# Expert tiles of 64 + 64 rows from two experts, with two matmuls of 64 columns in place of one of 128

## The chip, the cores and the metric

The kernel runs on one core of one Trainium2 chip. The metric is the device time of one launch in microseconds. The kernel before was run three times; the median is 3267.53 us, the lowest 3266.27 and the highest 3268.45.

## What is computed

Two layers work on x with 1024 tokens and 1024 channels. Each layer has a mixer (four branches: forgetting attention, retention, a gated recurrence, attention to memory tokens; gates; an output projection; a layer norm) and then a mixture of experts with a second layer norm. The change touches the mixture of experts:

```python
N_EXPERTS, N_GROUPS, EXPERTS_PER_GROUP, TOP_K, D_EXPERT = 16, 4, 4, 2, 512

def grouped_moe(x, w_router, b_router, w_e_in, w_e_out):
    ...
    probs = jax.nn.softmax((xt @ w_router + b_router).astype(jnp.float32), axis=-1)
    grouped = probs.reshape(T, N_GROUPS, EXPERTS_PER_GROUP)
    g_sel = jnp.argmax(jnp.max(grouped, axis=-1), axis=-1)
    in_group = jnp.take_along_axis(grouped, g_sel[:, None, None], axis=1)[:, 0]
    top_p, top_i = lax.top_k(in_group, TOP_K)
    ...
    h = lax.ragged_dot(xs, w_e_in, group_sizes)
    h_gate, h_up = jnp.split(h, 2, axis=-1)
    y = lax.ragged_dot(jax.nn.silu(h_gate) * h_up, w_e_out, group_sizes)
    ...
```

Every token goes to two experts of one group of four, so 2048 rows in all are spread over 16 experts. For each expert, w_e_in is 1024 x 1024 (4 MB in f32) and w_e_out is 512 x 1024 (2 MB). The reference's router, evaluated on the reference's inputs, gives these rows per expert:

```
layer 1: 126 123 120 139 103 113 134 118 134 143 130 163 132 115 131 124
layer 2: 133 130 113 130 106 122 125 125 133 127 106 158 148 119 136 137
```

## The kernel before

The program is written by hand for each engine, in one block per engine, and nothing reorders it: each queue runs in the order of the text, and semaphores tie the queues together. A loop over the two layers holds everything.

Precision is bought by splitting. A f32 matrix goes to a high f16 part (scaled and rounded by ScalarE) and a low f16 part (the rest, made by VectorE in `low_part`, L959), and a product is three f16 matmuls: high x high, high x low, low x high.

**Before the expert loop** the router runs (L1260 to L1322), and then VectorE works out for each of the 2048 (token, expert) pairs which tile and which row of it the pair gets (L1325 to L1375). A tile holds 128 rows of one expert, so an expert with n rows has ceil(n/128) tiles, at least one. Two small matmuls turn the places into a list of source rows (L1387) and weights (L1427) per tile. A table `tab` in SBUF holds, for each tile, the expert and the number of weight loads so far; it is written at L1394 to L1417. The engines read it with `value_load` (a register is filled from SBUF; L383 in `loads`).

**The expert loop** runs over the tiles. TensorE's order in one step is (L1914 to L1919): `first_product(i + 1)`, `transpose_rows(i + 2)`, `second_product(i)`, `transpose_hidden(i + 1)`. The first product (L1884) has 8 chunks k of 128 channels, six matmuls each; the stationary operand is the 128 transposed rows of the tile, and the moving one is 512 columns of the expert's matrix. The second (L1903) has 4 chunks of six. Each chunk waits for the low part of its piece of the matrix (`ei_lo`, `eo_lo`) and then releases it (`wei_used`, `weo_used`).

ScalarE's order in one step (`act_step`, L865): read the table three times; if the next tile has a new expert, `ei_high` (8 chunks, L837); `store_rows` (L863, the weighted result to YROW); `hidden_high` (L852); if this tile has a new expert, `eo_high` (4 chunks, L843); `silu` of the next tile (L856); `row_high` of the one after (L848). VectorE's order (L1464 to L1472) is the same pattern: three table reads, `ei_low`, `hidden_low`, `eo_low`, `hidden` (L1453), `row_low`. All the low parts stand at L959.

SyncE loads the f32 matrices in chunks of 512 KB: w_e_in into WEI (the OT buffer), w_e_out into WEO (half of the RA buffer). A chunk is loaded when the low part of its predecessor is made. GpSimd gathers the rows of tile i + 2 from DRAM (L563) and adds the results of tile i - 1 to y_sum (L578).

## Time and profile before

| | us |
|---|---|
| median of three runs | 3267.53 |
| the profiled execution, first to last instruction (span) | 3261.6 |
| expert loop, layer 1, first L1884 to the end of the last L1903 | 1164.6 to 1596.5 |
| expert loop, layer 2 | 2782.2 to 3206.8 |
| TensorE busy | 2936.3 (90% of the span) |
| VectorE busy | 1544.9 (47%) |
| ScalarE busy | 1141.0 (35%) |

The profile holds one execution; its only time is its span, and the median of the runs lies 5.9 us above that, with what lies outside the first and last instruction. The page gives busy time for each engine, the span in slices with TensorE's granted clock, DMA queues, the chain of work that ended last, and the costliest groups of instructions. A busy time is the union of the instructions' times, so that matmuls that overlap are not counted twice, while the mean of one is its own duration. A row such as "L1884 PE MATMUL PA<-XT,RA 128*128 128x512 f16" names the line, the engine, the operation, the buffers, the array's rows*columns in use and the shape of the moving operand. "[0.98 <-issue]" behind a timeline row is idle time of the engine before it, and what ended it.

### The profile page before, as it was taken

The page shows a single profiled execution, that of the slowest core. Times are in us where ns is not written, and L with a number is a line of the kernel's source. Part 1 is how long each engine was busy: PE and PEld are TensorE (multiplying, and loading weights), DVE is VectorE, ACT ScalarE, POOL GpSimd, SP SyncE. Part 2 cuts the span into 40 slices and gives each one's busy share as a digit, 9 for nine tenths or more (in the row PEclk, how much of TensorE's full clock was granted, in tenths as well). Part 3 has the DMA queues.
Part 4 walks back from the last instruction along what each step waited for, and adds up shares of the span by engine and source line. Part 5 has one row for each costly group of instructions (what it writes and reads, how often), then busy time and mean ns, then how long its engine had stood idle before and what let it go on. Part 6 is the DMA issues. An engine that isn't in the chain of part 4 may idle for free.

```text
span 3261.6 us, 47086 instructions
## 1 busy us (share of the span) xinstructions
PE 2936.3 (90%) x15578; PEld 1590.7 (49%) x15579; DVE 1544.9 (47%) x2575; ACT 1141.0 (35%) x1781; POOL 352.2 (11%) x272
## 2 busy tenths in 40 slices
PE   6899898999998779999678998989999986899994
PEld 4556654555444434444344566545544444444442
DVE  3233455344344477646533334543443444477665
ACT  3223413222222246546432234032222321366563
POOL 0000000000002312222310000000000022122223
PEclk9989989999999889999778898999999997999996
DMA  6100101111114368977721001011111143599974
GB/s 241 65 1 1 52 1 33 49 42 40 49 58 165 136 239 304 330 241 228 231 100 65 1 1 52 1 49 33 49 49 49 59 168 117 192 334 333 343 245 142
DMA packets 150901, 398.60 MB, mean 122 GB/s; under 512 B 13700, under 2 KB 58928, under 8 KB 149904
## 3 DMA queue, kind: packets, MB, share of 16 engines
q1 hardware_dynamic: 133104, 327.65, 27.4%
q0 software_dynamic: 14816, 54.12, 6.8%
q10 hardware_dynamic: 2816, 14.68, 1.2%
q8 instruction: 98, 1.61, 0.2%
q14 instruction: 67, 0.55, 0.1%
HBM read 343.97 MB, written 56.63 MB: 123 GB/s over the span
## 4 chain that ended last, share of the span: by engine, by line
PE 68%; issue 11%; DVE 5%; DMA 3%; PEld 3%; ACT 3%; DVEq 2%; POOLq 2%; POOL 2%; SPq 1%; PEldq 0%; ACTq 0%
PE PA L1884 13%; PE PA L1528 10%; PE PA L1529 10%; PE PA L1530 10%; PE PB L1903 6%; PE PC L1509 3%; PE PB L1530 2%; PE PB L1528 2%; PE PB L1529 2%; POOLq L559 2%; DMA RA<-x_rows,BR 2%; PE PB L1622 1%; PE PD L1649 1%; POOL RC L560 1%; PEld PA L1528 1%
## 5 line engine op out<-in xcount | busy, mean ns | idle before, releaser
L1884 PE MATMUL PA<-XT,RA 128*128 128x512 f16 x2304 | 512.0, 383 | 11.2 <-DVE RA L959 6.3
L1528 PE MATMUL PA<-XT,W 128*128 128x512 f16 x1216 | 462.6, 380 | 6.2 <-DVE W L959 5.5
L1529 PE MATMUL PA<-XT,W 128*128 128x512 f16 x1216 | 462.4, 380 | 0.0
L1530 PE MATMUL PA<-XT,W 128*128 128x512 f16 x1216 | 462.3, 380 | 0.0
L1884 PEld LDWEIGHTS PA<-XT,RA 128*128 128x128 f16 x2304 | 226.5, 99 | 279.4 <-issue 16.3
L959 DVE SCALAR_TENSOR_TENSOR XT<-OT,XT 128x1024 f16<-128x1024 f32 x256 | 294.9, 1220 | 49.1 <-ACT XT L837 47.5
L959 DVE SCALAR_TENSOR_TENSOR W<-W 128x512 f16<-128x512 f32 (+2 forms) x320 | 199.4, 661 | 169.6 <-ACT W L644 157.4
L1903 PE MATMUL PB<-W,WK 128*128 128x512 f16 x1152 | 262.6, 385 | 6.6 <-DVE W L959 4.4
L763 ACT ACTIVATE WK<-PA,bT 128x512 f32<-128x512 f32 x128 | 88.0, 687 | 494.4 <-PE PA L1530 494.1
L837 ACT ACTIVATE XT<-OT 128x1024 f16<-128x1024 f32 x240 | 230.7, 1044 | 43.3 <-issue 43.3
L1528 PE MATMUL PA<-W,XT 128*128 128x512 f16 (+1 forms) x640 | 233.9, 366 | 13.0 <-DVE W L959 12.1
L1529 PE MATMUL PA<-W,XT 128*128 128x512 f16 (+1 forms) x640 | 233.2, 364 | 0.0
L1530 PE MATMUL PA<-W,XT 128*128 128x512 f16 (+1 forms) x640 | 232.7, 364 | 0.0
L1164 DVE SCALAR_TENSOR_TENSOR MKV<-WK,PB 128x512 f32<-128x512 f32 x96 | 66.1, 688 | 338.0 <-PE PB L1530 338.0
L644 ACT ACTIVATE W<-W 128x512 f16<-128x512 f32 (+2 forms) x320 | 181.6, 603 | 117.0 <-DVE W L959 65.3
L1528 PEld LDWEIGHTS PA<-XT,W 128*128 128x128 f16 x1216 | 120.6, 99 | 146.2 <-issue 9.6
L1530 PEld LDWEIGHTS PA<-XT,W 128*128 128x128 f16 x1216 | 119.3, 98 | 144.4 <-issue 1.7
L1529 PEld LDWEIGHTS PA<-XT,W 128*128 128x128 f16 x1216 | 119.2, 98 | 136.1 <-issue 1.7
L551 POOL TENSOR_TENSOR st<-st,CO 128x4 f32<-128x4 f32 x16 | 16.2, 1013 | 1532.3 <-DVE st L1213 1532.3
L1903 PEld LDWEIGHTS PB<-W,WK 128*128 128x128 f16 x1152 | 114.1, 99 | 136.9 <-issue 10.6
L687 ACT ACTIVATE WK<-WK,nm 128x128 f32<-128x128 f32 (+7 forms) x64 | 49.7, 776 | 302.7 <-DVE nm L1037 302.7
L959 DVE SCALAR_TENSOR_TENSOR W<-RA,W 128x1024 f16<-128x1024 f32 x128 | 148.1, 1220 | 4.8 <-ACT W L843 4.8
(327 smaller groups left out, 4156.5 us busy)
## 6 DMA issues: line engine op xcount, KB each, us to landing
OT<-in_w_e_in_dram SPq DMA_DIRECT2D x256, 512.0 KB
RA<-in_w_e_out_dram SPq DMA_DIRECT2D x128, 512.0 KB
W<-in_w_in_dram SPq DMA_DIRECT2D x104, 512.0 KB, 4.5
W<-in_w_branch_dram SPq DMA_DIRECT2D x32, 256.0 KB, 4.8
W<-in_w_out_dram SPq DMA_DIRECT2D x16, 512.0 KB, 5.3
x_rows<-RC SPq DMA_DIRECT2D x16, 512.0 KB, 5.1
y_sum<-RC SPq DMA_DIRECT2D x16, 512.0 KB, 5.8
OT<-y_sum SPq DMA_DIRECT2D x16, 512.0 KB, 4.4
```

The source lines that it names most:

```text
L559: pool.drain()
L644: nc.scalar.activation(WS[slot][:, k, 0, 0:n], W[slot][:, k + SPARE, 0:n], ACT.Copy, scale=SW).then_inc(w_hi, 1)
L763: nc.scalar.activation(TH[g % 2], PA[:, g % 2, :], ACT.Tanh, bias=bT[:, 6 + n * KD + d:7 + n * KD + d], scale=0.5 * UN).then_inc(g_sig, 1)
L837: nc.scalar.activation(EIS[:, 0, k, :], WEI[:, k, :], ACT.Copy, scale=SW).then_inc(ei_hi, 1)
L959: return stt(dst, src, scale, high, ALU.mult, ALU.subtract)
L1164: stt(acc if place == 0 else ups, TH[g % 2], 1.0, up, ALU.add, ALU.mult).then_inc(g_mul, 1)
L1509: q = nc.tensor.transpose(flat(dst)[:, k * P:(k + 1) * P], src[:, k * P:(k + 1) * P], ident)
L1528: mm(dst, lhs(0), rhs(0), start=first, stop=False)
L1529: mm(dst, lhs(0), rhs(1), start=False, stop=False)
L1530: return mm(dst, lhs(1), rhs(0), start=False, stop=last)
L1884: q = mm(PA[:, half, :], ROWS[:, a, k * P:(k + 1) * P], EIS[:, b, k, half * HALF:(half + 1) * HALF], start=k == 0 and a + b == 0, stop=k = ...
L1903: q = mm(PB[:, half, :], HIDS[:, a, k * P:(k + 1) * P], EOS[:, b, k, half * HALF:(half + 1) * HALF], start=k == 0 and a + b == 0, stop=k = ...
```

## The change

A tile now has two halves of 64 rows. The groups of experts 0 and 2 (experts 0 to 3 and 8 to 11) are the left side, groups 1 and 3 the right side. Each side lays its own experts end to end in units of 64 rows; step i takes unit i of the left side in its first 64 rows and unit i of the right side in its last 64. An expert's unit count is ceil(n/64), at least one, and the number of steps is the larger of the two sides' sums. The table now holds two experts per step.

- **TensorE.** Every matmul of the two products becomes two: 64 stationary columns each, into PSUM partitions 0 to 63 with the left expert's matrix as the moving operand, and 64 to 127 with the right one's. Transposes are as before.
- **SBUF.** `EIS` and `EOS` (the split matrices) exist once per side: the right side's w_e_in goes to RC, where X1 of all tiles stood (X1 now has two buffers, and GpSimd waits for the store of tile t - 2 before it writes tile t). `STAGE[s]` is one 4 MB landing buffer per side, for w_e_in and w_e_out alike. The loads are 1 MB each. The second half of the next w_e_in is loaded as the present one has been converted, w_e_out takes the first half, and the first half of the next w_e_in can only be loaded when w_e_out has been converted (`eo_lo`).
- **ScalarE and VectorE.** One expert is converted with the same instructions as before, so all 16 take as many. In one step the order is: left w_e_in, right w_e_in, (`store_rows` on ScalarE,) the hidden rows, left w_e_out, right w_e_out, and w_e_in of a side that has a new expert twice in a row. Every one of these six places has its own table reads: 14 in one step, where there were 3.
- **Before the loop.** The first w_e_in of the right side is converted as well: three chunks inside the layer norm, three behind it, and two between the selection and the ranks. So are w_e_out of both sides. The table of places is for 40 steps instead of 32, and the part of the table that counted loads is gone.

```diff
-TILES = 2 * T // P + E
+SIDE = E // 2
+HP = P // 2
+TILES = 2 * T // HP + SIDE
...
-        WEI = OT[:, :].rearrange("p (c t) -> p c t", c=8)
-        WEO = RA[:, 0:4 * T].rearrange("p (k n) -> p k n", k=KF)
...
+        STAGE = [t[:, :].rearrange("p (c t) -> p c t", c=8) for t in (OT, RA)]
+        EIS = [t[:, :].bitcast(F16).rearrange("p (k s n) -> p k s n", s=2, k=KD) for t in (XT, RC)]
+        EOS = [W[i][:, 0:8, :].rearrange("p k n -> p (k n)").bitcast(F16).rearrange("p (k s n) -> p k s n", s=2, k=KF)
+               for i in (1, 0)]
...
+                with sp.Fori(1, last + 1) as i:
+                    old = [expert(sp, i - 1, s) for s in range(2)]
+                    new = [expert(sp, i, s) for s in range(2)]
+                    for s in range(2):
+                        with sp.If(old[s] < new[s]):
+                            for q in range(2):
+                                sp.wait_ge(ei_lo[s], (c0 + new[s]) * KD + (2 * q + 2))
+                                sp.sem_inc(passed, 1)
+                                load_out(s, q, number(new[s], s))
+                    for s in range(2):
+                        with sp.If(old[s] < new[s]):
+                            with sp.If(new[s] < SIDE - 1):
+                                here = number(expert(sp, i, s, SIDE - 2) + 1, s)
+                                for q in (2, 3):
+                                    sp.wait_ge(ei_lo[s], (c0 + new[s]) * KD + (2 * q + 2))
+                                    sp.sem_inc(passed, 1)
+                                    load_in(s, q, here, STAGE[s])
+                                for q in range(2):
+                                    sp.wait_ge(eo_lo[s], (c0 + new[s]) * KF + (2 * q + 2))
+                                    sp.sem_inc(passed, 1)
+                                    load_in(s, q, here, STAGE[s])
...
+                def in_low(i):
+
+                    for s in range(2):
+                        old, now, new = expert(v, i - 1, s), expert(v, i, s), expert(v, i + 1, s)
+                        with v.If(2 * now < old + new):
+                            ei_low(s, c0 + new)
...
                 with v.Fori(1, last) as i:
-                    c0, c1, c2 = loads(v, i - 1), loads(v, i), loads(v, i + 1)
-                    with v.If(c1 < c2):
-                        ei_low(c1)
+                    in_low(i)
                     hidden_low(i)
-                    with v.If(c0 < c1):
-                        eo_low(c0)
+                    out_low(i)
+                    in_after_out_low(i)
                     hidden(i + 1)
                     row_low(i + 2)
...
-                        pe.wait_ge(ei_lo, c * KD + (k + 1))
+                        for s in range(2):
+                            pe.wait_ge(ei_lo[s], c[s] * KD + (k + 1))
                         for a, b in ((0, 0), (0, 1), (1, 0)):
                             for half in range(2):
-                                q = mm(PA[:, half, :], ROWS[:, a, k * P:(k + 1) * P],
-                                       EIS[:, b, k, half * HALF:(half + 1) * HALF],
-                                       start=k == 0 and a + b == 0, stop=k == KD - 1 and a == 1)
+                                for s in range(2):
+                                    q = mm(PA[s * HP:(s + 1) * HP, half, :], ROWS[:, a, k * P + s * HP:k * P + (s + 1) * HP],
+                                           EIS[s][:, k, b, half * HALF:(half + 1) * HALF],
+                                           start=k == 0 and a + b == 0, stop=k == KD - 1 and a == 1, skip_group_check=True)
                         q.then_inc(wei_used, 1)
```

ScalarE's step follows VectorE's, and `second_product` changes as `first_product` does.

**TensorE, top of the expert loop.** Of the kernel before, the first two chunks of `first_product` (L383 are the reads of the table, L1881 the wait for a chunk's low part):

```order
4234 L383 TENSOR_LOAD tab
4235 L383 ISA x3
4236 L383 TENSOR_LOAD tab
4237 L383 ISA x2
4238 L1879 ISA
4239 L1881 ISA
4240 L1884 MATMUL PA<-XT,RA 128x512 x6
4241 L1881 REGISTER_ALU
4242 L1884 MATMUL PA<-XT,RA 128x512 x6
```

The same place in the changed kernel, the first half of chunk 0 (XT holds the left side's matrix, RC the right side's, W the rows):

```order
4329 L1986 ISA
4330 L1989 ISA x2
4331 L1993 MATMUL PA<-XT,W 64x512
4332 L1993 MATMUL PA<-RC,W 64x512
4333 L1993 MATMUL PA<-XT,W 64x512
4334 L1993 MATMUL PA<-RC,W 64x512
4335 L1993 MATMUL PA<-XT,W 64x512
4336 L1993 MATMUL PA<-RC,W 64x512
```

Six matmuls of a chunk become twelve, left and right in turn, behind a wait for the chunk of both sides.

**VectorE, top of the expert loop.** Before, between `row_low` of the step before and the first chunk of a new w_e_in (L959 are low parts):

```order
1395 L1464 ISA
1396 L383 TENSOR_LOAD tab
1397 L383 ISA x3
1398 L383 TENSOR_LOAD tab
1399 L383 ISA x3
1400 L383 TENSOR_LOAD tab
1401 L383 ISA x2
1402 L1466 COMPARE_AND_BRANCH
1403 L1435 ISA
1404 L959 SCALAR_TENSOR_TENSOR XT<-OT,XT 128x1024
```

In the changed kernel (low parts stand at L1027, the reads at L382), between the last chunk of the left side's w_e_in and the first of the right side's:

```order
1442 L1027 SCALAR_TENSOR_TENSOR XT<-OT,XT 128x1024
1443 L1531 UNCONDITIONAL_BRANCH
1444 L382 ISA
1445 L382 TENSOR_LOAD tab
1446 L382 ISA x3
1447 L382 TENSOR_LOAD tab
1448 L382 ISA x3
1449 L382 TENSOR_LOAD tab
1450 L382 ISA x2
1451 L1531 ISA
1452 L1531 COMPARE_AND_BRANCH
1453 L1518 ISA
```

The right side's first chunk stands behind all eight of the left side's and behind three more reads.

## Rows read from the trace of the kernel before

**Rows 1.** The page: busy time of each engine, share of the span, instructions.
```profile
PE 2936.3 (90%) x15578; PEld 1590.7 (49%) x15579; DVE 1544.9 (47%) x2575; ACT 1141.0 (35%) x1781; POOL 352.2 (11%) x272
```
**Rows 2.** Timeline of TensorE, layer 2: start, duration, engine, line, idle before.
```profile
2798.84 10.53 PE L1884 MATMUL PA<-XT,RA 128*128 128x512 f16 x48 [1.35 <-DVE RA L959]
2809.20 1.04 PE L1509 MATMUL PC<-CO,RA 128*128 128x128 f32 x8
2810.08 5.34 PE L1903 MATMUL PB<-W,WK 128*128 128x512 f16 x24
2815.26 0.60 PE L1892 MATMUL PD<-CO,WK 128*128 128x128 f32 x4
2815.69 10.52 PE L1884 MATMUL PA<-XT,RA 128*128 128x512 f16 x48
```
**Rows 3.** Groups of instructions: busy us, mean ns of one, idle before and releaser.
```profile
L863 ACT ACTIVATE WK<-PB,BR 128x1024 f32<-128x1024 f32 x48 | 52.9, 1103 | 107.0 <-DMA y_sum<-WK,BR 56.9 <-PE PB L1903 50.0
L1884 PEld LDWEIGHTS PA<-XT,RA 128*128 128x128 f16 x2304 | 226.5, 99 | 279.4 <-issue 16.3 <-DVE XT L959 6.6
```
**Rows 4.** Timeline of VectorE, then ScalarE, while a w_e_in is converted.
```profile
2811.34 1.23 DVE L959 SCALAR_TENSOR_TENSOR RA<-PC,RA 128x1024 f16<-128x1024 f32 x1 [0.61 <-ACT RA L848]
2813.83 9.17 DVE L959 SCALAR_TENSOR_TENSOR XT<-OT,XT 128x1024 f16<-128x1024 f32 x8 [1.27 <-ACT XT L837]
2822.92 0.68 DVE L959 SCALAR_TENSOR_TENSOR WK<-PD,WK 128x512 f16<-128x512 f32 x1
...
2812.28 7.69 ACT L837 ACTIVATE XT<-OT 128x1024 f16<-128x1024 f32 x8 [0.98 <-issue]
```
**Rows 5.** Timeline of VectorE one step later, while w_e_out is converted.
```profile
2835.07 4.63 DVE L959 SCALAR_TENSOR_TENSOR W<-RA,W 128x1024 f16<-128x1024 f32 x4 [0.25 <-ACT W L843]
```
**Rows 6.** Timeline of TensorE after idle time: loop start, and a late gather.
```profile
2782.24 13.17 PE L1884 MATMUL PA<-XT,RA 128*128 128x512 f16 x48 [2.45 <-DVE RA L959]
...
2946.92 1.09 PE L1509 MATMUL PC<-CO,RA 128*128 128x128 f32 x8 [2.47 <-DMA RA<-x_rows,BR]
2947.84 7.03 PE L1903 MATMUL PB<-W,WK 128*128 128x512 f16 x24
```
**Rows 7.** The reads of the table, L383: duration ns min/median/max, first and last start.
```profile
L383 ACTq TENSOR_LOAD <-tab x140: 271/281/1243, 1178.5 to 3198.3; - x140
L383 DVEq TENSOR_LOAD <-tab x140: 298/306/1349, 1179.6 to 3199.8; - x140
```
**Rows 8.** DMA issues of the page: KB each, us from issue to landing.
```profile
W<-in_w_in_dram SPq DMA_DIRECT2D x104, 512.0 KB, 4.5
```
**Rows 9.** Timeline of TensorE in retention: full-width, half-row and half-column matmuls.
```profile
434.37 1.00 PE L1706 MATMUL PB<-RA,WK 128*128 128x64 f32 x8
435.30 0.66 PE L1710 MATMUL PB<-rstate,WK 64*128 64x64 f32 x8
435.89 0.45 PE L1715 MATMUL PD<-RA,WK 128*64 128x64 f32 x8
436.28 0.66 PE L1689 MATMUL PC<-CO,WK 128*128 128x128 f32 x4
```
**Rows 10.** Groups of VectorE, 2755 to 2783 us, ahead of the loop.
```profile
L1389 DVE TENSOR_TENSOR BR<-BR,WK 128x512 f16<-128x512 f16 x3 | 2.1, 689 | 0.1
L1410 DVE TENSOR_TENSOR WK<-WK 128x512 f32<-128x512 f32 x1 | 0.7, 692 | 0.1
L1328 DVE COPY WK<-PD 128x128 f32<-128x128 f32 x1 | 0.3, 292 | 0.5 <-PE PD L1851 0.5
```
**Rows 11.** Windows: length, busy us of each engine, clock, DMA share, GB/s.
```profile
1164.00:1597.00 433.00, 414.13 (x2016) 203.58 (x2016) 271.80 (x257) 247.62 (x277) 96.88 (x91) 0.98 0.81 274
2782.00:3207.00 425.00, 412.72 (x2016) 202.62 (x2016) 271.28 (x257) 246.86 (x276) 90.16 (x91) 0.99 0.81 280
2927.00:3090.00 163.00, 155.27 (x760) 75.87 (x759) 121.57 (x115) 109.11 (x121) 35.52 (x36) 0.99 0.96 344
```

**Rows 12.** Timeline of TensorE, first and last first product of each loop, the last second product.
```profile
1164.58 13.05 PE L1884 MATMUL PA<-XT,RA 128*128 128x512 f16 x48 [2.46 <-DVE RA L959]
...
1568.05 10.52 PE L1884 MATMUL PA<-XT,RA 128*128 128x512 f16 x48
...
1589.44 7.04 PE L1903 MATMUL PB<-W,WK 128*128 128x512 f16 x24 [4.38 <-DVE W L959]
...
3180.53 10.52 PE L1884 MATMUL PA<-XT,RA 128*128 128x512 f16 x48
...
3199.80 7.04 PE L1903 MATMUL PB<-W,WK 128*128 128x512 f16 x24 [2.25 <-DVE WK L959]
```

More of the change, by code:

```diff
@@ new lines, in in_low, with in_after_out_low @@
+                def in_low(i):
+                    for s in range(2):
+                        old, now, new = expert(v, i - 1, s), expert(v, i, s), expert(v, i + 1, s)
+                        with v.If(2 * now < old + new):
+                            ei_low(s, c0 + new)
+                def in_after_out_low(i):
+                    for s in range(2):
+                        old, new = expert(v, i - 1, s), expert(v, i + 1, s)
+                        with v.If(old + 1 < new):
+                            ei_low(s, c0 + new)
@@ new lines, in eo_low, with out_low @@
+                def eo_low(s, c):
+                    for k in range(KF):
+                        v.wait_ge(eo_hi[s], c * KF + (k + 1))
+                        low_part(EOS[s][:, k, 1, :], STAGE[s][:, k, :], SW, EOS[s][:, k, 0, :]).then_inc(eo_lo[s], 1)
+                def out_low(i):
+                    for s in range(2):
+                        old, new = expert(v, i - 1, s), expert(v, i, s)
+                        with v.If(old < new):
+                            eo_low(s, c0 + new)
@@ L1473, in _ @@
                 hidden_low(last)
-                c0, c1 = loads(v, before_last), loads(v, last)
-                with v.If(c0 < c1):
-                    eo_low(c0)
+                out_low(last)
                 for t in range(NT + 3):
@@ L1893, in transpose_hidden, with second_product @@
                     q.then_inc(hid_tr, 1)
-                def second_product(i, c):
+                def second_product(i):
+                    c = [c0 + expert(pe, i, s) for s in range(2)]
                     pe.wait_ge(hid_lo, g0 + i + 1)
@@ L1965, in constants @@
     put("ones", np.ones((P, P)))
-    put("thr", np.tile(np.where(np.arange(8) == 0, -1, np.arange(8) * P), (P, 1)))
+    put("thr", np.tile(np.where(np.arange(16) == 0, -1, np.arange(16) * HP), (P, 1)))
+    put("side", np.tile(np.arange(E) // SIDE * FAR * HP, (P, 1)))
     put("iota128", np.tile(i, (P, 1)))
```

374 lines of the change are left out of this document (208 added, 166 removed).

## Prediction

> **What bounds the kernel now.** I read the page first. TensorE is busy for 90% of the span [rows 1]; see there that no other engine reaches half. Next come the windows over the two expert loops [rows 11]: TensorE is busy for 414 of 433 us and 413 of 425 us at a clock of 0.98 and 0.99 of full speed, VectorE for 272 and 271. So an expert step is TensorE's. The timeline of one step shows it whole [rows 2]: the first products start at 2798.84 and 2815.69, 16.85 us apart, and nothing waits in between. Of that, 72 matmuls are 10.36 + 5.18 us (0.216 each), and the rest is twelve transposes. The two windows have a third message: 274 and 280 GB/s on average, but 344 GB/s at a DMA share of 0.96 where experts of one tile follow each other. The loads have little left there, and they are part of what follows.
>
> **Fewer steps.** The loop runs 48 times in all, as `store_rows` shows [rows 3]; the counts per expert, rounded up to 128, give 24 + 24. Rounded up to 64 they give, in layer 1, 21 units on the left (starts 0 2 4 6 9 12 15 18) and 19 on the right (0 2 4 7 9 12 14 17); in layer 2, 21 on the left (0 3 6 8 11 14 16 18) and 19 on the right (0 2 4 6 8 11 13 16). The larger sum counts: 42 steps, six fewer. If a step costs what it does now, that is 6 x 16.85 = **-101 us**.
>
> **Do the two halves run side by side?** Each step has 144 matmuls of 512 columns. Retention already has matmuls into half the columns with all 128 rows: L1715. Eight of them take 0.39 us from 435.89 to the next group, 49 ns each with a weight load each, while eight at full width take 0.93 us [rows 9]. Full-width and half-width ones stream the same 64 f32 columns, so at 49 ns, with a change of shape inside the 0.39 us, the halves must overlap in pairs. I take 0.216 us for a pair of 512 columns; TensorE's 15.5 us for a step's products stay.
>
> **Changes of shape.** A step goes from transposes at full width to half-width products and back twice, four changes. The retention rows bound one: 0.39 us hold four pairs and a change, and two changes cannot cost more than that together, so 0 to 0.2 us each. I take 0.12, about 0.5 us in each of the some 28 steps in which TensorE does not wait anyway: **+14 us** (0 to 34). The Trainium skill, "TensorEngine Tiling (Array Packing)", Tiling Modes, Key Properties, says that changing the tiling mode drains TensorE, whereas changing the tile does not. The rows agree in so far as the group ends later than four pairs need, and by that rule alone the term would not be zero.
>
> **Both sides start an expert together.** This is the largest cost. Before, with the first product at T = 2798.84, VectorE's first low part of a new w_e_in starts at 2813.83, T + 15.0, and eight take 9.17 us, 1.136 from start to start [rows 4]. TensorE wants chunk 0 at T + 16.85, so one expert fits with 0.6 us to spare, and TensorE uses a chunk in 1.30 us, slower than VectorE makes it. With two, the right side's chunk 0 stands behind eight left ones: it is ready at 15.0 + 8 x 1.136 + 1.22 = T + 25.3, which is 8.4 us late. After idle time TensorE is slow: 2.47 us of idle time made the next 24 matmuls last 7.03 in place of 5.34, and a loop's first product takes 13.17 in place of 10.5 [rows 6]. I take 2.0 for that. Starts coincide at 2, 4, 9 and 12 in layer 1 and at 6, 8, 11 and 16 in layer 2: 8 x 10.4 = **+83 us**. Bounds: 8 x 8.4 = 67 if the clock holds, 8 x 11 = 88.
>
> **Only the right side starts one** (7, 14, 17 and 2, 4, 13). Its conversion stands behind three more table reads. Between the start of `row_low` at 2811.34 and the first low part at 2813.83, VectorE got 1.23 us of work and three reads [rows 4]; with 0.3 us for a read alone [rows 7] and its register work I put one at 0.76, three at 2.3, less the 0.6 to spare: 6 x 1.7 = **+10 us**. The bound below is zero, if the reads pass under `row_low`.
>
> **The shared landing buffer.** The first half of the next w_e_in is loaded only when the present w_e_out is converted. Before, the four low parts of w_e_out start at 2835.07, 19.4 us after the first product at 2815.69 [rows 2, 5]. With both sides and two more reads the last is made at 19.4 + 1.5 + 8 x 1.136 = T + 30. A load of 512 KB lands after 4.5 us [rows 8], one of 1 MB after some 6, at T + 36. If the expert has two units, ScalarE wants it at 16.85 + 13.4 = T + 30.3 (it began at 2812.28, 13.4 after its first product). Where only the right side goes on (step 14 of layer 1, 13 of layer 2) nothing covers this: 6 us late and 2 to 4 in waiting for all of it and in clock, 10 each, **+20 us**. Where both go on (4; 8 and 16) the left side's conversion hides most.
>
> **Table reads on a full VectorE.** In a loop, VectorE has 176 low parts of matrices (200 us), 21 times 2.6 us for rows and hidden values, and 20 x 14 reads of 0.76 us (213 us). TensorE needs 21 x 16.85 = 354 us. The 255 us of work fit, all of it at 468 us does not: what counts is how many reads pass under a running instruction. Those behind a conversion can. After a double w_e_out, though, four more reads hold up `hidden` and `row_low` of the next step, and the next conversion starts late. I count 1 to 4 us in some eight steps next to coinciding starts, **+20 us**, between 0 and 130.
>
> **Before the loop.** Two of the right side's chunks are put between selection and ranks, where VectorE idles for 0.5 us [rows 10]: 2 x 1.136 - 0.5 = 1.8. Five operations of 16 x 32 elements at 0.69 become 16 x 40, 0.17 more each, and some small ones come in; four operations like L1410 at 0.69 go, two grow. With a first gather that shares the DMA with 6 MB of weights I take 3 us per layer, **+6 us** (0 to 10). The other six chunks lie in the layer norm, where VectorE waits for TensorE and GpSimd.
>
> **What goes away.** From the first to the last first product the loops now have 403.5 - 23 x 16.85 = 15.9 and 398.3 - 387.6 = 10.7 us over that [rows 6, 12], part of it late low parts where experts of one tile follow each other, and layer 1's second step; no expert has one unit now. Late gathers [rows 6] stay. **-8 us** (0 to -24).
>
> **Sum:** -101 + 14 + 83 + 10 + 20 + 20 + 6 - 8 = +44 us. The profiled span is 3261.6, so 3306; the median lies 5.9 above it: 3267.5 + 44 = **3311.5, predicted 3312 us**, 1.3% slower.
>
> **The rivals.**
>
> *It gets faster:* the reads pass under running work, the loads land in time, a change of shape costs nothing, and only the double starts are left: -101 + 83 + 6 - 8 = -20, 3247 us. For it speaks that at 13.3 us of work VectorE has room in a mean step; against it, that in the only place where the trace shows reads ahead of a conversion they cost 1.27 us of idle time. It decides at 44 us of hidden cost. Chance 0.17.
>
> *VectorE becomes the bound:* no read overlaps. 468 + 15 us for the ends in place of some 428: +55 a loop, +116 in all with the start, 3384 us. Against it: the read's 0.3 us fell inside `row_low`'s 1.23. Chance 0.12.
>
> *The halves do not run side by side,* the change does not do what it says: 15.5 us more per step, 42 x 32.4 = 1361 in place of 48 x 16.85 = 809, +552 us with the double starts hidden, some 3818 us. L1715's 49 ns speak against it. Chance 0.03.
>
> *Weight loads are exposed:* a load lasts 99 ns [rows 3], and 42 x 72 of them in the open would be +299 us beside the +44, 3611 us. Now they are hidden: 0.216 us per matmul with a load of 0.099 each. The Trainium skill, "TensorE: Matmul & The Clock Gate", Part 3, What overlaps and what doesn't, says that a weight load overlaps a running matmul only when the row group differs, and both halves here use all rows. By that rule the loads would show now as well; the rows disagree, so the chance is 0.02.
>
> *No difference:* half of the 44 us of hidden cost is there and half is not, so that the sum falls within 0.2%. Chance 0.06.
>
> **How the numbers follow.** My forecast has 0.60 with a range of its own of 3280 to 3350, from the bounds of the terms above. To leave out no more than 2 in 10, the range takes in half of the faster case and most of VectorE's: **3250 to 3372 us**; what is left out is the other half of the faster case (0.08), the two cases of TensorE (0.05) and a tail of VectorE's. About 0.2%, 6.5 us, is what a measurement of this kernel tells from no change. Faster: 0.17. The same: the 0.06 and 0.02 from the edges of its neighbours, 0.08. Slower: 0.75.
>
> **What would show each step right or wrong.** `store_rows` 42 times and 144 matmuls per step. In a step in which no expert starts, first products 17.0 to 17.5 us apart: 32 would mean no overlap, 24 exposed loads. Before steps 2, 4, 9, 12 and 6, 8, 11, 16, idle time of TensorE of 8 us or more that a low part of the right side ends, and next to it a dip of the granted clock. Waits of 1 to 2 us before 7, 17 and 2, 4, and up to 10 before 14 and 13, the latter with ScalarE waiting for a w_e_in transfer. Reads of the table that stand in VectorE's idle time rather than under an instruction. The prediction is wrong if these waits are short or sit elsewhere: if the sum of TensorE's idle time in the loops is below 60 us, the kernel is faster than before; if VectorE has no idle time in them at all, the reads bind it.

## The result, and the profile after

The changed kernel takes 3308.53 us (median of four runs, 3307.14 to 3309.41), the kernel before 3266.9 on the same chip: ratio 1.0133, 95% interval 1.0119 to 1.0147. It is 1.3% slower. The profiled span is 3306.2 us, 44.6 more than before.

The page answers [rows 1]: TensorE works 65 us less, and the kernel takes longer. The groups of instructions answer [rows 3]: 42 steps, half-width matmuls, and 115 us of idle time in front of the first product that the right side's (RC's) low part ends.

```profile
PE 2871.1 (87%) x18098; PEld 1583.8 (48%) x18099; DVE 1546.1 (47%) x2553; ACT 1124.9 (34%) x1757; POOL 335.8 (10%) x248
```
```profile
L1993 PE MATMUL PA<-XT,W 128*64 128x512 f16 x2016 | 471.9, 397 | 125.6 <-DVE RC L1027 114.9 <-DVE W L1027 8.2 <-issue 2.4
...
L1993 PEld LDWEIGHTS PA<-XT,W 128*64 128x64 f16 x2016 | 227.6, 115 | 351.4 <-DVE RC L1027 118.7 <-issue 49.4
...
L916 ACT ACTIVATE WK<-PB,BR 128x1024 f32<-128x1024 f32 x42 | 46.4, 1105 | 105.8 <-PE PB L2015 98.7 <-DMA y_sum<-WK,BR 7.1
```

The windows over the loops answer [rows 11]. TensorE has 380 and 384 us of work in them, for 414 and 413 before, but the loops have become longer, and the clock fell from 0.98 and 0.99 to 0.93 and 0.91 (columns as there):

```profile
1168.00:1612.00 444.00, 379.98 (x3276) 199.44 (x3276) 254.85 (x239) 227.98 (x252) 81.39 (x79) 0.93 0.71 238
2784.00:3246.00 462.00, 383.94 (x3282) 202.60 (x3284) 265.46 (x262) 229.74 (x254) 86.57 (x81) 0.91 0.71 237
```

The second window begins ahead of the loop, whose first product starts at 2799.51. The timeline of TensorE in a step that waits for nothing answers [rows 2]: the first products start at 3207.48 and 3224.87, 17.39 us apart, left and right halves start together, and pairs follow each other as full-width ones did. The halves do run side by side.

```profile
3207.48 0.40 PE L1993 MATMUL PA<-XT,W 128*64 128x512 f16 x1
3207.48 0.40 PE L1993 MATMUL PA<-RC,W 128*64 128x512 f16 x1
...
3217.96 1.09 PE L1615 MATMUL PC<-CO,MKV 128*128 128x128 f32 x8
3218.98 5.37 PE L2015 MATMUL PB<-W,WK 128*64 128x512 f16 x48
3224.28 0.66 PE L2001 MATMUL PD<-CO,WK 128*128 128x128 f32 x4
3224.87 0.40 PE L1993 MATMUL PA<-XT,W 128*64 128x512 f16 x1
```

And a coinciding start, step 2 of layer 1, whose step before began at T = 1183.82, on VectorE and then TensorE; it answers [rows 4, 6]. The left side's eight low parts start at T + 15.3, the right side's stand right behind them, and TensorE waits 8.24 us for the first and then runs at the lower of its two clock levels for a while (granted clock 0.50 from 1209.6 to 1212, pairs 0.42 us apart in place of 0.216):

```profile
1199.16 9.17 DVE L1027 SCALAR_TENSOR_TENSOR XT<-OT,XT 128x1024 f16<-128x1024 f32 x8 [1.45 <-ACT XT L888]
1208.25 4.62 DVE L1027 SCALAR_TENSOR_TENSOR RC<-RA,RC 128x1024 f16<-128x1024 f32 x4
```
```profile
1209.52 0.64 PE L1993 MATMUL PA<-XT,W 128*64 128x512 f16 x1 [8.24 <-DVE RC L1027]
1209.53 0.63 PE L1993 MATMUL PA<-RC,W 128*64 128x512 f16 x1
1209.95 0.63 PE L1993 MATMUL PA<-XT,W 128*64 128x512 f16 x1
```

ScalarE ahead of step 14 of layer 1, where only the right side starts an expert: it waits 13.11 us for w_e_in, and TensorE then 10.01 us for VectorE.

```profile
1451.35 1.02 ACT L901 ACTIVATE W<-PC 128x1024 f16<-128x1024 f32 x1 [0.42 <-PE PC L1615]
1465.49 2.00 ACT L888 ACTIVATE RC<-RA 128x1024 f16<-128x1024 f32 x2 [13.11 <-DMA RA<-in_w_e_in_dram]
```

**The 44.6 us by terms.** From first product to first product I took each step apart: what it lasts when nothing waits, TensorE's idle time in it, and the time lost where pairs are 0.42 us apart. From the first to the last first product the two loops last 415.8 and 425.4 us, before 403.5 and 398.3.

| term | predicted | in the trace |
|---|---|---|
| six steps fewer, 16.85 each | -101 | -101 |
| changes of width: 40 intervals x 0.54 | +14 | +22 |
| eight coinciding starts: 81 idle, 16 clock | +83 | +97 |
| right side alone (7, 17; 2, 4; the +10 was for six starts, with 14 and 13) | +10 | +19 |
| steps 14 and 13 (landing buffer): 20.6 idle, 4.1 clock | +20 | +25 |
| reads on a full VectorE | +20 | in the rows above |
| idle time and slow clock in the other steps, 33 us before and 11 after | -8 | -22 |
| outside the loops | +6 | +5 |
| sum | +44 | +45 |

The first loop's first product starts at 1168.17, 3.6 us later than before. The longest wait stands before step 16 of layer 2. It is 15.92 us, and 16.69 with 0.76 us in front of the transposes ahead of it:

```profile
3152.92 0.64 PE L1993 MATMUL PA<-XT,W 128*64 128x512 f16 x1 [15.92 <-DVE RC L1027]
```

### The profile page after: what moved, and what is told of

The parts are those of the page before. It is cut to its first block, busy times and chain, and to the rows that moved or that the text cites. A ratio compares the mean times of both kernels' runs of the same rounds, so it can differ in the third digit from the quotient of the medians.

```text
span 3306.2 us, 55209 instructions
## 1 busy us (share of the span) xinstructions
PE 2871.1 (87%) x18098; PEld 1583.8 (48%) x18099; DVE 1546.1 (47%) x2553; ACT 1124.9 (34%) x1757; POOL 335.8 (10%) x248
## 4 chain that ended last, share of the span: by engine, by line
PE 60%; issue 11%; DVE 7%; DMA 6%; DVEq 4%; ACT 4%; PEld 3%; POOL 2%; SPq 2%; ACTq 1%; POOLq 1%; PEldq 0%
PE PA L1634 10%; PE PA L1635 10%; PE PA L1636 10%; PE PA L1993 9%; PE PB L2015 3%; PE PC L1615 2%; DVEq L382 2%; DMA RA<-in_w_e_in_dram 2%; DVE W L1027 2%; PE PB L1636 2%; PE PB L1634 2%; PE PB L1635 2%; PE PB L1728 1%; POOL RC L597 1%; PE PD L1755 1%
## 5 line engine op out<-in xcount | busy, mean ns | idle before, releaser
L1993 PE MATMUL PA<-XT,W 128*64 128x512 f16 x2016 | 471.9, 397 | 125.6 <-DVE RC L1027 114.9
L1993 PE MATMUL PA<-RC,W 128*64 128x512 f16 x2016 | 471.9, 397 | 0.0
L1993 PEld LDWEIGHTS PA<-XT,W 128*64 128x64 f16 x2016 | 227.6, 115 | 351.4 <-DVE RC L1027 118.7
L1027 DVE SCALAR_TENSOR_TENSOR W<-W 128x512 f16<-128x512 f32 (+2 forms) x320 | 199.5, 661 | 173.2 <-ACT W L679 160.3
L2015 PE MATMUL PB<-W,WK 128*64 128x512 f16 x2016 | 227.3, 382 | 5.8 <-DVE WK L1027 4.4
L1993 PEld LDWEIGHTS PA<-RC,W 128*64 128x64 f16 x2016 | 227.4, 115 | 0.0
L583 POOL TENSOR_TENSOR st<-st,CO 128x4 f32<-128x4 f32 x16 | 16.2, 1013 | 1534.5 <-DVE st L1281 1534.5
L2015 PEld LDWEIGHTS PB<-W,WK 128*64 128x64 f16 x2016 | 111.7, 110 | 108.6 <-issue 13.9
L1027 DVE SCALAR_TENSOR_TENSOR XT<-OT,XT 128x1024 f16<-128x1024 f32 x128 | 148.0, 1220 | 24.0 <-ACT XT L888 24.0
```

The lines of the kernel that those rows point to most:

```text
L1027: return stt(dst, src, scale, high, ALU.mult, ALU.subtract)
L1993: q = mm(PA[s * HP:(s + 1) * HP, half, :], ROWS[:, a, k * P + s * HP:k * P + (s + 1) * HP], EIS[s][:, k, b, half * HALF:(half + 1) * HALF] ...
L2015: q = mm(PB[s * HP:(s + 1) * HP, half, :], HIDS[:, a, k * P + s * HP:k * P + (s + 1) * HP], EOS[s][:, k, b, half * HALF:(half + 1) * HALF] ...
```

## The experiments

Each ratio is to the kernel before on the same chip, with its 95% interval; 0.001 is 3.3 us. The changed kernel has 1.0133. Three kernels leave out part of a matrix; layer 2's router then sees other values and its steps may differ, so the reading of those is from layer 1.

**1. The halves alone.** Of the kernel before, in both products:

```diff
-q = mm(PA[:, half, :], ROWS[:, a, k * P:(k + 1) * P], EIS[:, b, k, ...], ...)
+for s in range(2):
+    q = mm(PA[s * 64:s * 64 + 64, half, :], ROWS[:, a, k * P + s * 64:k * P + s * 64 + 64], EIS[:, b, k, ...], ...)
```

> The kernel before, with one edit: every matmul of both expert products is two of 64 stationary columns (PSUM partitions 0 to 63 and 64 to 127), both with the same expert's matrix. Steps, conversions, table reads and loads stay as they were. In the changed kernel a step that waits for nothing takes 17.39 us in place of 16.85. Theory: the 0.54 us is the four changes between full and half width, so it is here too: unwaited steps 17.39 us apart, in some 40 of 48 steps, +22 us (3289; 3284 to 3293). Rival: the 0.54 us comes from two matrices and two waits per chunk: steps stay at 16.85 and the time at 3267. Rival: halves with the same moving operand do not run side by side: 72 x 0.216 more per step, some 4010.

Measured: 1.0044 (1.0028 to 1.0061), +14 us. TensorE's timeline, two first products that wait for nothing:

```profile
3178.60 0.41 PE L1885 MATMUL PA<-XT,RA 128*64 128x512 f16 x2
...
3195.99 0.41 PE L1885 MATMUL PA<-XT,RA 128*64 128x512 f16 x2
```

17.39 us, to the hundredth what a step of the changed kernel takes. So the 0.54 us belongs neither to the second matrix nor to the second wait. That it is a price of the four changes of width, 0.135 each, and not of each pair, shows in the step above against [rows 2]: the first product, with 48 pairs, grew from 10.36 to 10.48 us, and the second, with 24, from 5.18 to 5.30; each of the two groups of transposes grew by 0.14 to 0.16 as well. The time went up by 14 us and not by 46 x 0.54 = 25. Some waits are shorter here: the late gather behind the first product of step 12 of layer 1, 4.63 us before, is 2.09.

**2. Six reads at the head.**

```diff
-old, now, new = expert(v, i - 1, s), expert(v, i, s), expert(v, i + 1, s)   # in in_low, and so in out_low, in_after_out_low
+R = [[expert(v, i + d, s) for d in (-1, 0, 1)] for s in range(2)]           # once, ahead of in_low; ScalarE too
```

> The changed kernel, with each of the six table values of a step read once, at its head, on ScalarE and VectorE, in place of 14 reads. Before the left side's conversion all six now stand where three stood; before the right side's none where three stood. Theory (the reads cost time on a full VectorE, 20 us of the sum): 8 reads fewer per step, 0.76 us each where nothing runs beside them; in the eight coinciding steps the right side's first low part does not move (six reads ahead of it either way), so the gain is in eo_low, hidden and row_low and the conversion start after them: -8 to -20 us, 3289 to 3301. Rival (VectorE bound by reads): 21 x 8 x 0.76 = 128 us per loop would show as -100 or more. Rival (all hidden): 3308, within 3 us.

Measured: 1.0181 (1.0164 to 1.0198): 16 us slower than the changed kernel, with fewer than half of its reads. None of my three cases. VectorE ahead of a start of the left side alone (step 6, layer 1), first of the changed kernel, then here, where TensorE waits behind it:

```profile
1290.82 9.18 DVE L1027 SCALAR_TENSOR_TENSOR XT<-OT,XT 128x1024 f16<-128x1024 f32 x8 [1.35 <-ACT XT L888]
```
```profile
1297.19 6.90 DVE L1033 SCALAR_TENSOR_TENSOR XT<-OT,XT 128x1024 f16<-128x1024 f32 x6 [3.77 <-ACT XT L892]
1298.56 0.40 PE L2000 MATMUL PA<-XT,W 128*64 128x512 f16 x1 [1.56 <-DVE XT L1033]
```

Three more reads stand ahead of the first conversion on ScalarE and on VectorE. TensorE waits 1.3 to 2.1 us before each of the six left-only starts, and before none of them in the changed kernel. ScalarE's own idle time ahead of this conversion went from 1.58 to 3.45 us, 0.6 per read, and VectorE waits for ScalarE, so this run does not price VectorE's reads. Where a read stands counts here, and not their number alone. But the left-only starts are some 10 of the 16 us: late gathers of rows came in too, with waits of 4.15, 3.13 and 3.97 us before transposes of the rows where the changed kernel has none. Why they are late is not shown.

**3. All of VectorE's reads twice.**

```diff
+if eng in twice:                     # VectorE
+    eng.value_load(tab[0:1, bass.ds(2 * i + s, 1)], ...)
 return eng.value_load(tab[0:1, bass.ds(2 * i + s, 1)], ...)
```

> The changed kernel, with every table read of VectorE done twice, 28 per step. Theory: each coinciding step has six more reads ahead of the right side's first low part, 6 x 0.76 = 4.5 us, eight times, and steps in which one side starts 3 to 6 more, 1 to 4 us in six places: +36 to +70 us, 3345 to 3380. Rival (reads hidden): within 5 us of 3308.

Measured: 1.0544 (1.0526 to 1.0562), 134 us more than the changed kernel, twice the theory's upper end. VectorE and TensorE at step 4 of layer 1, where the changed kernel has 1.39 us of idle time ahead of the conversion and 10.02 before the first product:

```profile
1253.27 9.17 DVE L1032 SCALAR_TENSOR_TENSOR XT<-OT,XT 128x1024 f16<-128x1024 f32 x8 [3.21 <-ACT XT L892]
...
1263.63 0.64 PE L1998 MATMUL PA<-XT,W 128*64 128x512 f16 x1 [13.91 <-DVE RC L1032]
```

VectorE's idle time grew by 1.82 us for three more reads, 0.61 each. Waits before second products (0.5 to 4.2 us) come in as well, and the clock falls more often. At 14 reads the kernel stands where further ones are exposed; most of the first 14 were not, as run 9 shows.

**4. The second conversion in coinciding starts, cut.** Where both sides start, the left one's chunks are converted in 64 of 1024 columns:

```diff
+with v.If(2 * n0 < o0 + e0):
+    with v.If(2 * n1 < o1 + e1):
+        ei_low(0, c0 + e0, range(KD), 64)
+        ei_low(1, c0 + e1)
```

> The changed kernel; where both sides start an expert in one step, the left side's w_e_in is converted in its first 64 columns only, on ScalarE and VectorE (the rest of that conversion is left out; the result is another one). Nothing else is cut: reads and loads stay, w_e_out is converted in full. Theory (the second side's conversion stands behind the first's, 8.4 to 10 us of idle time and 2 of clock, eight times): the eight waits of 8 to 10 us go to 0 to 2 us, what remains is late transfers; -70 to -95 us, 3213 to 3238. Rival (transfers, not the conversion, are late in these steps): the waits shrink by less than half, above 3265.

Measured: 1.0039 (1.0025 to 1.0052), 3275 us, -31 us: not half of the theory, and in the region of the rival. By layer 1, the rival's reason does not hold for most of them: three of the four waits fell (8.24 to 2.60, 9.68 to 1.91, 8.16 to 2.90), but the one before step 4 rose from 10.02 to 12.32. TensorE at step 2 and 4, then ScalarE ahead of step 4:

```profile
1202.47 0.40 PE L2005 MATMUL PA<-XT,W 128*64 128x512 f16 x1 [2.60 <-DVE RC L1033]
...
1249.64 0.63 PE L2005 MATMUL PA<-XT,W 128*64 128x512 f16 x1 [12.32 <-DVE RC L1033]
```
```profile
1247.27 2.00 ACT L888 ACTIVATE RC<-RA 128x1024 f16<-128x1024 f32 x2 [7.90 <-DMA RA<-in_w_e_in_dram]
```

So there the transfer was late too. The edit also had a flaw: its branches needed all six values at the head, which cost the single starts 2 us each, as in run 2. Both were to be taken out before the price of a coinciding start could be read; runs 5 to 10 do that.

**5. Small transfers.** In the loop the loads bring 256 of 1024 columns.

```diff
-load_in(s, q, here, STAGE[s])
+load_in(s, q, here, STAGE[s], 256)    # and load_out
```

> The changed kernel; inside the expert loop the loads of w_e_in and w_e_out bring only the first 256 of 1024 columns (what the matrices would hold further right is left out; the result is another one). Order, waits and all work of the engines stay. Theory (late transfers are a cost of their own beside the conversions): the 10 us before step 14 of layer 1 and step 13 of layer 2 go to below 2, the waits over 8 us before steps 4 (layer 1) and 16 (layer 2) shrink to 8; -35 to -55 us against the changed kernel, ratio to the kernel before 0.996 to 1.003. Rival (my sum's 20 us for it): -20, ratio 1.007. Rival (the conversions alone set the waits): within 5 us, ratio 1.013.

Measured: 1.0019 (1.0009 to 1.0029), -37 us, as the theory had it. The waits before steps 4 and 14 of layer 1, 10.02 and 10.01 in the changed kernel:

```profile
1253.37 0.64 PE L1993 MATMUL PA<-XT,W 128*64 128x512 f16 x1 [8.53 <-DVE RC L1027]
...
1458.59 0.40 PE L1993 MATMUL PA<-XT,W 128*64 128x512 f16 x1 [1.93 <-DVE RC L1027]
```

All four coinciding starts of that layer are now 8.25 to 8.79: that is the conversion alone, next to the 8.4 predicted. The wait before step 17 fell too, from 5.51 to 1.94, while the one before step 7 did not (3.67).

**6. The landing halves the other way.**

```diff
-STAGE[s][:, 2 * q:2 * q + 2, :]          # w_e_out
+STAGE[s][:, 4 + 2 * q:6 + 2 * q, :]
 # SyncE: first half of the next w_e_in, then w_e_out, then, after eo_lo, the second half of w_e_in
```

> The changed kernel with the halves of the landing buffer used the other way: the first half of the next w_e_in (chunks 0 to 3) is loaded as soon as the present one's chunks 0 to 3 are converted; w_e_out lands in the other half, and the second half of w_e_in (chunks 4 to 7, wanted some 4 to 5 us later) is what waits for w_e_out. Nothing else changes. Theory (a w_e_in chunk 0 that lands late costs its lateness, and the lateness can be hidden behind the first four chunks): the waits before 14 and 13 fall from 10 to 2 or less, as with small loads; -20 to -40 us, ratio 1.001 to 1.007. Rival: w_e_out, now issued some 7 us later, turns into the late one: no gain or slower, ratio 1.012 to 1.020.

Measured: 1.0175 (1.0158 to 1.0192), 14 us slower. Both theories were right in part. The wait before step 14 is 1.99 us in place of 10.01. But where the other side had started an expert one step earlier, w_e_out came late: the right side's in step 7 of layer 1, ScalarE below, and the left side's in steps 15 of layer 1 and 14 of layer 2. TensorE waited 5.12, 7.06 and 7.05 us before the second product:

```profile
1329.67 0.59 ACT L907 ACTIVATE WK<-PD 128x512 f16<-128x512 f32 x1
1343.34 2.00 ACT L897 ACTIVATE W<-RA 128x1024 f16<-128x1024 f32 x2 [13.08 <-DMA RA<-in_w_e_out_dram]
```

By the edit's order, SyncE first waits for the other side's w_e_out to be converted, and then issues 2 MB of this side's w_e_in ahead of it. That the order of the queue was at fault, and not the use of the buffer, is what run 10 tests.

**7. All reads behind the hidden rows.** Eight reads stand behind `hidden_low`, and `in_low` of the next step is the end of the loop's body, with no read ahead of it.

```diff
+hidden_low(i)
+R = read_all(v, i, (-1, 0, 1, 2))
+out_low(i, R)
 ...
+in_low(i + 1, [r[1:] for r in R])
```

> The changed kernel with all table reads of a step (now eight, for four steps on two sides) in one place, behind the hidden rows' conversion, where VectorE waits for TensorE in most steps; the w_e_in conversions of the next step move to the end of the loop body, with no read ahead of or between them. Conversions and their order stay. Theory (the reads that cost are those in front of w_e_in conversions: six reads at the head instead of three made left-only starts 1.6 to 1.9 us late, 0.6 each): the right side's first low part comes 6 x 0.6 = 3.6 us earlier in each of the eight coinciding steps, single right starts 3 us earlier: -30 to -50 us, ratio 0.998 to 1.004. Rival (where a read stands makes no difference, only the count: 8 against 14, and 6 gave +16): within 10 us of the changed kernel. Rival (late transfers take what the reads give back): -15 us, ratio 1.009.

Measured: 1.0179 (1.0162 to 1.0196), 15 us slower, on the other side of zero from the theory and its last rival. The reads ahead of the single starts are gone (no wait before step 7, 3.09 in the changed kernel; 11.08 remain before step 14, for its transfer), but w_e_out was late by 1.3 to 2.8 us nearly each time. ScalarE in step 3 of layer 1, eight reads in 4.01 us:

```profile
1229.89 0.59 ACT L909 ACTIVATE WK<-PD 128x512 f16<-128x512 f32 x1
1234.49 3.90 ACT L899 ACTIVATE W<-OT 128x1024 f16<-128x1024 f32 x4 [4.01 <-issue]
```

So eight reads are not free behind the hidden rows either: TensorE waits for both conversions, of w_e_in and of w_e_out.

**8. Both, and the left side early.** Runs 6 and 7 together, and in front of `hidden(i + 1)`, if both sides start at step i + 2, `ei_high` and `ei_low` of the left side.

> Both of the former (landing halves the other way, reads in one place), and where both sides start an expert in one step the left side's w_e_in is converted half a step earlier, ahead of the hidden product and the rows, behind TensorE's use of the old matrix chunk by chunk. Theory (the coinciding starts cost 97 us because 16 conversions start only at T + 15): the left one ends before T + 15, so the right one stands there alone and the eight waits of 8 to 10 us fall to 0 to 4; with the transfers and reads -90 to -130 us, ratio 0.974 to 0.986, faster than the kernel before. Rival (VectorE has no room: hidden product and rows come late instead): -40 us, ratio 1.001.

Measured: 1.0119 (1.0102 to 1.0136), 5 us less than the changed kernel, which the two intervals do not tell apart; neither theory. The early conversion does what it should where nothing else is late (TensorE before step 2 of layer 1, below: 0.80 us in place of 8.24), but w_e_out is late as in run 6 (waits up to 8.66 us), and in five of the eight the left side's conversion, now ahead of the hidden product, holds that up by 5 to 8 us.

```profile
1201.31 0.40 PE L2017 MATMUL PA<-XT,W 128*64 128x512 f16 x1 [0.80 <-DVE RC L1041]
```

**9. Three reads.** Left and right expert in one value:

```diff
+stt(by_step[:, :, 0:1], by_step[:, :, 1:2], 16.0, by_step[:, :, 0:1], ALU.mult, ALU.add)
+both = [eng.value_load(tab[0:1, bass.ds(2 * (i + d), 1)], ...) for d in (-1, 0, 1)]
+R = [eng.snap(b & 7, ...) for b in both], [eng.snap(b >> 4, ...) for b in both]
```

> The changed kernel; the two experts of a step are packed in one table value (left + 16 x right), and ScalarE and VectorE read three values at the head of a step, as many as in the kernel before, and take them apart in registers, in place of 14 reads. Where six reads at the head made left-only starts 1.6 to 1.9 us late, three do not. Theory (each read in front of a conversion is 0.63 us, seen as load 0.31, register work 0.18 and the rest): the right side's conversion starts three reads = 1.9 us earlier where transfers are not what is late (5 coinciding starts, 5 of right-only), and the reads behind a double w_e_out no longer delay the hidden product: -15 to -30 us, ratio to the kernel before 1.004 to 1.009. Rival (reads hidden, the loss of run e2 has another cause): within 5 us of the changed kernel, 1.012 to 1.015.

Measured: 1.0099 (1.0081 to 1.0116), -11 us for the -15 to -30 of the theory; only its weak end, 1.009, lies inside the interval. Its place is right: the waits before steps 7 (layer 1) and 2 (layer 2), 3.09 and 1.68 in the changed kernel, are gone; below is the first product of step 7. Seven of the eight waits before coinciding starts are 7.9 to 10.6 us, much as in the changed kernel (8.52 before step 2 for 8.24): the reads between left and right conversion had been hidden there. The eighth, before step 16 of layer 2, fell from 15.92 to 8.87; this run does not show why. Late gathers come in here too (3.11, 2.33 and 2.35 us before transposes of the rows).

```profile
1312.85 0.40 PE L2007 MATMUL PA<-XT,W 128*64 128x512 f16 x1
```

**10. And the landing buffer, with the queue in order.** SyncE's loads of a step, in short:

```diff
+for s in range(2): if start(s, i): wait ei_lo[s] (6, 8); load_out(s, q)
+for s in range(2): if start(s, i): load_in(s, 0..1) of the next expert
+for s in range(2): if start(s, i - 1): wait eo_lo[s] (2, 4); load_in(s, 2..3)
```

> As e9, and the landing halves the other way as in e6, with SyncE's order mended: w_e_out is issued ahead of the next w_e_in, and the second half of w_e_in, which waits for w_e_out to be converted, is issued one step later, behind the loads of an expert that the other side starts in that step. Theory (e6 lost at the second product, 5 to 7 us in four steps, because w_e_out stood behind 2 MB of w_e_in and behind a wait for the other side's w_e_out): those waits go, the gain before steps 14, 13 and 17 (8 us each and 2 of clock) stays: -20 to -35 us against e9, ratio 0.995 to 1.003. Rival (the DMA itself is full where both sides go on after two steps, 12 MB in 35 us): -10 us, ratio 1.003 or more.

Measured: 1.0003 (0.999 to 1.0015), -31 us to run 9: the kernel is level with the one before. Before step 14 TensorE waits 0.15 us; the waits before the four coinciding starts of layer 2, 9.36, 10.10, 8.53 and 15.92 us in the changed kernel, are 8.77, 8.72, 8.70 and 8.79, the last of them below. DMA at its limit, the rival, showed in one place: 5.03 us inside the first product of step 4 of layer 2, for the late second half. Late gathers stay, up to 3.00 us in layer 1, and the coinciding starts of that layer spread from 7.59 to 9.24.

```profile
1465.07 0.40 PE L2020 MATMUL PA<-XT,W 128*64 128x512 f16 x1 [0.15 <-DVE RC L1050]
...
3116.71 0.63 PE L2020 MATMUL PA<-XT,W 128*64 128x512 f16 x1 [8.79 <-DVE RC L1050]
```

**11. And the left side early, where VectorE has room.** Run 10, with four packed reads behind the hidden rows; the early conversion is bound to the left side not having started at step i:

```diff
+with v.If(2 * n0 < o0 + e0):
+    with v.If(2 * n1 < o1 + e1):
+        with v.If(o0 < p0 + 1):
+            ei_low(0, c0 + e0)       # ahead of hidden(i + 1) and row_low(i + 2); ScalarE too
```

> As e10, with the table values read behind the hidden rows' conversion, and the left side's w_e_in converted half a step earlier where both sides start an expert and the left one's last start is more than two steps back (steps 2, 9, 12 of layer 1, 6 and 11 of layer 2). Theory (a coinciding start costs 8 us because 16 conversions begin at T + 15; with eight of them done before, 1 to 4 us): five of the eight waits fall from 8 or more to 1 to 4, -25 to -40 us and some of the clock; ratio 0.984 to 0.994, faster than the kernel before. Rival (VectorE is full in these steps, the wait moves to the hidden product): equal to e10 within 5 us.

Measured: 0.9960 (0.9946 to 0.9974), median 3252.13 us: faster than both kernels, 14 us less than run 10 and less than expected. VectorE ahead of step 2 of layer 1, then TensorE there and at step 12:

```profile
1192.02 9.69 DVE L1060 SCALAR_TENSOR_TENSOR XT<-OT,XT 128x1024 f16<-128x1024 f32 x8 [2.70 <-ACT XT L909]
1201.62 0.68 DVE L1608 SCALAR_TENSOR_TENSOR WK<-PA,WK 128x512 f32<-128x512 f32 x1
1202.23 1.22 DVE L1060 SCALAR_TENSOR_TENSOR W<-PC,W 128x1024 f16<-128x1024 f32 x1
1203.36 5.76 DVE L1060 SCALAR_TENSOR_TENSOR RC<-RA,RC 128x1024 f16<-128x1024 f32 x5
```
```profile
1206.19 0.40 PE L2043 MATMUL PA<-XT,W 128*64 128x512 f16 x1
...
1414.31 0.63 PE L2043 MATMUL PA<-XT,W 128*64 128x512 f16 x1 [1.73 <-DVE RC L1060]
```

The left matrix is converted behind TensorE's use of the old one, from T + 4.9, and step 2 waits for nothing. In the other four the waits moved in part to the transposes of the hidden rows (2 to 6 us), as the rival said, so that 3.3 to 7.4 us remain of 7.6 to 9.2; in step 9 of layer 1, 7.4 of 7.6, nothing is won. Steps 4 (layer 1) and 8 and 16 (layer 2) are left out by the condition and keep 6.7 to 9.4. Two things changed at once, the early conversion and the place of the reads, and no run tells their shares of the 14 us apart.

**12. The price of a coinciding start, clean.** Run 10 with the cut of run 4, three reads at the head.

> The kernel of e10, where few waits but the eight of coinciding starts are left (8.5 to 9.3 us each in its trace, 2.3 us of slow clock behind most); where both sides start an expert, the left side's w_e_in is converted in its first 64 columns only, as in e4 (the rest is left out; the result is another one). Table reads stay three, at the head. Theory (the second of two conversions is what these waits are): each of the eight falls to 0 to 1.5 us and the clock stays up: 8 x (8.7 + 2.2 - 1) = -79 us against e10, ratio 0.972 to 0.980. Rival (in e4 the waits fell by much less in all, since transfers and the reads of the branches took their place): -45 us or less, ratio 0.986 or more.

Measured: 0.9830 (0.9807 to 0.9853), -57 us to run 10: between the theory and the rival. In layer 1 the four waits fell from 8.5, 8.7, 7.6 and 9.2 to 1.34, 0.67, 1.59 and 2.19, the clock stayed up in these four steps, and the loop, from first to last first product, went from 403.0 to 368.7 us. That is 8.6 per coinciding start, net, for the 9.9 expected; waits of some 1 us for w_e_out and late gathers stand in other steps.

```profile
1202.57 0.40 PE L2028 MATMUL PA<-XT,W 128*64 128x512 f16 x1 [1.34 <-DVE RC L1054]
...
1239.97 0.40 PE L2028 MATMUL PA<-XT,W 128*64 128x512 f16 x1 [0.67 <-DVE RC L1054]
```

## Why the prediction was right, point by point

The time (3312 predicted, 3308.5 measured) and the sign came out as forecast, and the main mechanism, six steps saved against eight coinciding starts, is the one that the runs show. That the sum came so close is luck: in the table the terms that were put too small make 36 us and those put too large 35.

- **Fewer steps, halves side by side, weight loads hidden**: right. 42 steps, 17.39 us apart; the rival of serial halves would show 32 and that of exposed loads 24.
- **Changes of shape**: the size of one was right (0.135 us, I took 0.12), the count was not. I let steps that wait for a conversion absorb it; in the table every interval carries it, +22 for +14. Run 1 shows it apart from the other changes.
- **Coinciding starts**: the mechanism and its arithmetic were right. Run 5 (8.25 to 8.79) and the trace of run 10 (8.7 to 8.8 in layer 2) give 8.6 us of conversion per start for 8.4, and the clock 16.2 / 8 = 2.0. Shown by taking the conversion out in run 12. The other 12 us of the 97 are idle time beyond that; before steps 4 of layer 1 and 8 and 16 of layer 2 ScalarE waits for a transfer of w_e_in.
- **Landing buffer**: mis-sized, +20 for about +37 (25 before steps 14 and 13, 12 in the coinciding starts; run 5 gives 37 in all, but it also shortens the wait before 17 and has other steps in layer 2, so that the match is rough). The step that failed is "where both go on (4; 8 and 16) the left side's conversion hides most": before these, TensorE waited 10.0, 10.1 and 16.7 us where 8.7 is conversion. Before step 16 the left side's own w_e_in was late (ScalarE waits 5.08 and 1.77 us for it), which its conversion can't hide. Before 14 and 13 it was 12 each for the 10 I took.
- **Right side alone**: +10 for +19, and the +10 counted six starts, two of which (14 and 13) stand in the landing buffer's term. Waits of 3.1, 1.7 and 4.5 us stand before 7, 2 and 4, of 7.0 before 17 (1.48 of it in the transposes ahead). The reads are a part of it: run 9 takes out 3.1 and 1.7. Before 17 small loads leave 1.94 us (run 5), so most of that is transfers. Before 4 ScalarE waits 6.94 us for w_e_in in the changed kernel, and run 10 moves TensorE's wait and does not take it out: 5.03 us inside the product.
- **Reads on a full VectorE**: +20 for 11 (run 9), a good part of which are those same right-only starts. A read takes 0.61 us in front of due work (run 3) for the 0.76 that I took. That the reads behind a running conversion cost nothing was right: in step 2 of layer 1 the right side's low parts follow the left ones without a gap. The rival of a VectorE that is bound by its reads is not far off: with 28 reads the time rose by 134 us.
- **What goes away**: -8 for -22. I kept the late gathers; in the kernel before transposes of the rows wait 15.5 us for them in the loops, in the changed kernel not at all. Why is open. That a step which waits for a conversion gives the gather time does not settle it: in run 10, step 4 of layer 1 waits 8.73 us for a conversion and then 3.00 for a gather.
- **Before the loop**: +6 for +5.

The faster rival decided at 44 us of hidden cost, and run 10 bears it out from the other side: with reads and transfers mostly out of the way (42 us), the kernel is level with the one before, and what is left is in the main six steps saved against eight coinciding starts and the changes of width.

## What to carry to other kernels

If two streams are merged to share an engine, their peaks can coincide: work it out from the real schedule, not from mean load. Here VectorE and ScalarE had room on average, and eight coinciding starts took back nearly all that six saved steps had brought (97 of 101 us). Then ask of each conversion what the earliest moment is at which its target is free, and place it there, with the transfer and the register reads that stand ahead of it; a transfer queue must follow the order in which its data is wanted, waits included.

## What the runs showed of the hardware that I had not expected

- A table read costs its engine 0.5 to 0.6 us where it stands in front of work that is due (VectorE 1.82 us for three in run 3, ScalarE 1.87 for three in run 2 and 4.01 for eight in run 7), and only half of it is the load. VectorE's and ScalarE's queue (count: duration ns min/median/max, first and last start, forms):

```profile
L382 DVEq FUSED_REGOPS  x746: 64/183/211, 1182.7 to 3246.4; - x187
...
L382 ACTq TENSOR_LOAD <-tab x548: 271/277/1337, 1181.3 to 3244.5; - x183
...
L382 DVEq TENSOR_LOAD <-tab x548: 297/304/1510, 1182.4 to 3246.1; - x183
```

- A weight load of 64 columns is no shorter than one of 128: the median is 110 ns for 98 (the means, 115 and 99 [rows 3], take in stretches at the lower clock level). The two loads of a pair still hide under its 0.216 us, since they run at the same time. TensorE's weight loads in a step that waits for nothing:

```profile
3209.23 0.11 PEld L1993 LDWEIGHTS PA<-XT,W 128*64 128x64 f16 x1
3209.24 0.11 PEld L1993 LDWEIGHTS PA<-RC,W 128*64 128x64 f16 x1
3209.45 0.11 PEld L1993 LDWEIGHTS PA<-XT,W 128*64 128x64 f16 x1
```

- The clock did not follow the length of a wait alone: in the changed kernel 3.09 us before step 7 of layer 1 cost nothing, waits of 8 to 10 us between 1.3 (for 8.24) and 2.9 (for 9.36), and the one of 15.92 us 2.3.
